# Sixteen more tokens of layer 0 gathered, their expert rows dealt out over the partitions as eight shares a token

## The diff under test

Layer 0's dense part begins 16 tokens later: 192 columns instead of 208, and 48 scatter groups instead of 52. The first 16 tokens of tile 1 are gathered. Their 16 x 128 expert rows are dealt out over the 128 partitions, partition `s * 16 + t` taking share `s` (16 of the 128 picks) of token `t`, so that they need 16 more gathers of `u` and 16 of `v`. `XR` holds the 16 tokens eight times and is later overwritten with the sums of the shares; a matmul with the 0/1 matrix `SUMSEL` adds the eight shares of each token into the bank in which tile 1's dense result is transposed, the dense columns of these tokens being zero. Indices and weights of the shares are moved across partitions by 16 small DMAs from GpSimd. Some buffers change place, and more dots stand between the stages of the picks. Layer 1 is as before.

```diff
@@ -53,23 +53,33 @@
 EARLY_GATES = 3
 
 N0 = TT
-TD = T - N0
+EXTRA = [16, 0]
+SHARES = TT // 16
+SHARE_FROM = 60
+ROWS_OF = [NK + TT // SHARES, NK]
+USES = [2 * n for n in ROWS_OF]
+USED = [0, USES[0]]
+S_COL = [N0 + n for n in EXTRA]
+TD = 192
+QW = 208
 RING = 6
 USES_A_LAYER = 2 * NK
 GRING = 5
 GRP = 4
-TDS = [sum(RP[layer][1:]) for layer in range(DEPTH)]
+TDS = [sum(RP[layer][1:]) - EXTRA[layer] for layer in range(DEPTH)]
+QWS = [sum(RP[layer][1:]) for layer in range(DEPTH)]
+assert max(TDS) == TD and max(QWS) == QW
 GROUPS = [t // GRP for t in TDS]
 GROUPS_TO = [0, GROUPS[0]]
-DOTS_A_STAGE = [2, 1, 1, 2, 1, 2, 1, 1, 2, 1]
-DOTS_A_PICK = sum(DOTS_A_STAGE)
+DOTS_A_STAGE = [[2, 2, 1, 2, 1, 2, 2, 1, 2, 1], [2, 1, 1, 2, 1, 2, 1, 1, 2, 1]]
+DOTS_A_PICK = [sum(n) for n in DOTS_A_STAGE]
 
 EXP_AFTER = [12, 42, 76]
 SL_AFTER = [80, 100]
 SCATTER_FROM = 84
 HOTS = 4
-LONE_DOTS = 13
-DOTS_TO_WEIGH = 6
+LONE_DOTS = [19, 13]
+DOTS_TO_WEIGH = [14, 6]
 NORM_LOAD = 160
 BETWEEN = NK - SCATTER_FROM
 SCATTER_AT = [[SCATTER_FROM + s * BETWEEN // GROUPS[layer] for s in range(GROUPS[layer])] for layer in range(DEPTH)]
@@ -81,11 +91,21 @@
 
 def slots_of(layer, n):
 
-    return 1 if n < RP[layer][1] // GRP else 2
+    return 1 if n < (RP[layer][1] - EXTRA[layer]) // GRP else 2
 
 
 def weighed(layer, b):
     return len([s for s in range(GROUPS[layer]) if SCATTER_AT[layer][s] < b])
+
+
+def share_cols(s):
+
+    return slice(s * SLOTS // SHARES, (s + 1) * SLOTS // SHARES)
+
+
+def add_order(layer):
+
+    return list(range(SLOTS, ROWS_OF[layer])) + list(range(SLOTS))
 
 
 def dots_at(b):
@@ -308,39 +328,41 @@
...
+    EQ = place("hit", [TT, 64, TK], cell=[LNG_AT + 4 * 4 * NCAND])
+    IDX = place("gather_idx", [N0, ROWS_OF[0]], I32, cell=c)
+    G0 = place("gather_g", [N0, ROWS_OF[0]], cell=c)
+    DOTS = place("u_dot_x", [N0, ROWS_OF[0]], cell=c)
+    W0 = place("gather_w", [N0, ROWS_OF[0]], cell=c)
+    IXE = place("extra_idx", [EXTRA[0], SLOTS], I32, cell=c)
+    SUMSEL = place("share_sum", [TT, TT], cell=c)
+    XR = place("x_shared", [TT, D], cell=c)
+    YT = place("y_t", [128, C, QW], cell=[HOT0])
+    WF = place("fox_w_in", [128, 3, C, 512], cell=[RB0])
...
@@ -413,6 +435,7 @@
     act_weighed = sem("act_weighed")
     hot_a_ready, hot_b_ready = sem("hot_a_ready"), sem("hot_b_ready")
     idx_ready, rows_used, dots_gelu = sem("idx_ready"), sem("rows_used"), sem("dots_gelu")
+    x_shared, extra_idx_ready, shared_in = sem("x_shared"), sem("extra_idx_ready"), sem("shared_in")
     row_in = [sem(f"row_in{n}") for n in range(GRING)]
 
     f_in, f_exp, f_u, f_ln, f_ready, c_ready, kc_new = (
@@ -479,7 +502,7 @@
             computed(eng, ("v", layer, C - 1))
 
     def row_use(layer, n):
-        use = layer * 2 * SLOTS + n
+        use = USED[layer] + n
         return use % GRING, use // GRING
 
     block = ctx.enter_context(nc.Block())
@@ -562,6 +585,9 @@
         wf = a["fox_w_in"][0].rearrange("(c p) n -> p c n", p=128)
         sp.dma_start(WFF[:, :, :], wf[:, :, 3 * D:3 * D + H]).then_inc(wff_loaded, 16)
         sp.dma_start(BF[:, :], a["fox_b_f"].rearrange("l h -> h l")).then_inc(wff_loaded, 16)
+        sp.wait_ge(ln_done, 2)
+        for s in range(SHARES):
+            sp.dma_start(XR[s * EXTRA[0]:(s + 1) * EXTRA[0], :], X[0:EXTRA[0], 1, :]).then_inc(x_shared, 16)
         computed(sp, ("q12", 0, 5))
         for use in range(4):
             load_experts(0, use)
@@ -644,16 +670,26 @@
 
         def gather(layer, n):
             slot, turn = row_use(layer, n)
-            if layer * 2 * SLOTS + n >= GRING:
-                g.wait_ge(rows_used, layer * 2 * SLOTS + n - GRING + 1)
-            k = n % SLOTS
-            g.indirect_dma_start(out=ROWS[:, slot, :], out_offset=None, in_=v_rows if n >= SLOTS else u_rows,
+            if USED[layer] + n >= GRING:
+                g.wait_ge(rows_used, USED[layer] + n - GRING + 1)
+            rows = ROWS_OF[layer]
+            k = n if n < rows else add_order(layer)[n - rows]
+            g.indirect_dma_start(out=ROWS[:, slot, :], out_offset=None, in_=u_rows if n < rows else v_rows,
                                  in_offset=bass.IndirectOffsetOnAxis(ap=IDX[:, k:k + 1], axis=0)).then_inc(row_in[slot], 16)
 
         def experts(layer):
             g.wait_ge(idx_ready, 2 * layer + 1)
             computed(g, ("q12", layer, 7))
-            for n in range(2 * SLOTS):
+            for n in range(USES[layer]):
+                if n == SHARE_FROM and not layer:
+                    g.wait_ge(extra_idx_ready, 1)
+                    g.wait_ge(g_ready, 2)
+                    for s in range(SHARES):
+                        rows = slice(s * EXTRA[0], (s + 1) * EXTRA[0])
+                        g.dma_start(IDX[rows, SLOTS:], IXE[:, share_cols(s)]).then_inc(shared_in, 16)
+                        g.dma_start(G0[rows, SLOTS:], SLN[1][0:EXTRA[0], 2, share_cols(s)]).then_inc(shared_in, 16)
+                if n == SLOTS and not layer:
+                    g.wait_ge(shared_in, 2 * 16 * SHARES)
                 if n == SLOTS // 2:
                     g.wait_ge(idx_ready, 2 * layer + 2)
                 gather(layer, n)
@@ -828,7 +864,7 @@
                 name = ("u", layer, b)
                 begin(pe, name)
                 for c in range(C):
-                    last = pe.matmul(ps(name, 128, 0, TDS[layer]), lhsT=EXP[slot][:, c * 128:c * 128 + 128], rhs=XT[:, c, N0:N0 + TDS[layer]],
+                    last = pe.matmul(ps(name, 128, 0, TDS[layer]), lhsT=EXP[slot][:, c * 128:c * 128 + 128], rhs=XT[:, c, S_COL[layer]:S_COL[layer] + TDS[layer]],
                                      start=c == 0, stop=c == C - 1)
                 done(name, last)
                 if b in SL_AFTER:
@@ -864,6 +900,15 @@
                 if b < NK - 1:
                     last.then_inc(v_rows_used, 1)
 
+        def y_with_shares(layer, i, hf):
+            name = ("y", layer, i, hf)
+            pe.wait_ge(ln_done, NT * (2 * layer + 1) + 1)
+            begin(pe, name)
+            pe.matmul(ps(name, TT, 0, 512), lhsT=SUMSEL[:, :], rhs=XR[:, hf * 512:hf * 512 + 512], start=True, stop=False)
+            for q in range(4):
+                last = pe.matmul(ps(name, TT, q * 128, (q + 1) * 128), lhsT=YT[:, 4 * hf + q, 0:TT], rhs=IDENT[:, :], start=False, stop=q == 3)
+            done(name, last)
+
         def experts(layer):
             n = 2 * layer + 1
             x_transposes(n, [0])
@@ -878,7 +923,10 @@
                 for hf in range(2):
                     for c in range(4 * hf, 4 * hf + 4):
                         moved(pe, ("v", layer, c))
-                    transposes(("y", layer, i, hf), [(RP[layer][i], q * 128, YT[:, 4 * hf + q, O[i] - N0:O[i] + RP[layer][i] - N0]) for q in range(4)])
+                    if EXTRA[layer] and i == 1:
+                        y_with_shares(layer, i, hf)
+                    else:
+                        transposes(("y", layer, i, hf), [(RP[layer][i], q * 128, YT[:, 4 * hf + q, O[i] - N0:O[i] + RP[layer][i] - N0]) for q in range(4)])
 
         experts(0)
 
@@ -1084,7 +1132,7 @@
 
         def q_out(layer, kind, j):
             name = ("q" + kind, layer, j)
-            wide = 4 * R[0] if kind == "0" else 2 * TDS[layer]
+            wide = 4 * R[0] if kind == "0" else 2 * QWS[layer]
             out_of(name, QTS[layer][:, j % 4, 0:wide], ps(name, 128, 0, wide))
 
         def s_out(layer, kind, j, tiles):
@@ -1099,9 +1147,10 @@
             name = ("sl", layer, i)
             r = RP[layer][i]
             computed(act, name)
-            cols = slice(O[i] - N0, O[i] + r - N0)
-            act.copy(SLT[:, 0:3, cols], ps(name, 128, 0, 3 * r).rearrange("p (k t) -> p k t", k=3))
-            act.mul(SLT[:, 3:5, cols], ps(name, 128, r, 3 * r).rearrange("p (k t) -> p k t", k=2), -1.0).then_inc(bank_free[at[name][0]], 1)
+            lo = max(O[i], S_COL[layer])
+            cols = slice(lo - S_COL[layer], O[i] + r - S_COL[layer])
+            act.copy(SLT[:, 0:3, cols], ps(name, 128, 0, 3 * r).rearrange("p (k t) -> p k t", k=3)[:, :, lo - O[i]:r])
+            act.mul(SLT[:, 3:5, cols], ps(name, 128, r, 3 * r).rearrange("p (k t) -> p k t", k=2)[:, :, lo - O[i]:r], -1.0).then_inc(bank_free[at[name][0]], 1)
 
         def u_out(layer, b):
             name = ("u", layer, b)
@@ -1159,15 +1208,11 @@
                     lo = SCR_AT - RA0 + i * 4 * 2 * PH * NK
                     if at_byte - 4 * TD <= lo < at_byte:
                         act.wait_ge(sc_ready, layer * NT + i + 1)
-                if at_byte - 4 * TD <= PICK_AT - RA0 < at_byte:
-                    act.wait_ge(slots_found, 2 * NT * (layer + 1))
-                    act.wait_ge(idx_ready, 2 * layer + 2)
-                    act.wait_ge(g_ready, NT * (layer + 1))
                 u_out(layer, b)
                 if b in EXP_AFTER:
                     i = EXP_AFTER.index(b)
                     act.wait_ge(sc_ready, layer * NT + i + 1)
```

(91 more changed lines are left out.)

## What the kernel has to compute

```python
def chunk(xb):
    q = (xb @ w_q).reshape(PEER_CHUNK, PEER_HEADS, D_KEY)
    s1 = jnp.einsum('thc,hkc->thk', q[..., :D_HALF], keys1)
    s2 = jnp.einsum('thc,hkc->thk', q[..., D_HALF:], keys2)
    v1, i1 = lax.top_k(s1, PEER_TOPK)
    v2, i2 = lax.top_k(s2, PEER_TOPK)
    ...
    sc, j = lax.top_k(cand, PEER_TOPK)
    idx = jnp.take_along_axis(cand_idx, j, axis=-1)
    g = jax.nn.softmax(sc, axis=-1)
    act = jax.nn.gelu(jnp.einsum('thkd,td->thk', u[idx], xb))
    w = g * act
    return jnp.einsum('thk,thkd->td', w, v[idx])
```

## The kernel as it stood

| what | value |
|---|---|
| median of 3 | 2166.92 us (2166.36 to 2169.7) |
| profiled execution | 2164.58 us |
| its span | 2162.8 us |
| TensorE busy | 2091.4 us (97%) |
| VectorE busy | 1281.0 us (59%) |
| ScalarE busy | 515.0 us (24%) |
| GpSimd busy | 645.0 us (30%) |
| moved by DMA | 615.06 MB, mean 284 GB/s |

### Its profile

The page is one execution under the profiler, slowest core; times in us unless marked ns, Lnnn a source line. Parts: engine busy times, 40 slices in busy tenths (PEclk is TensorE's granted clock), DMA queues, the critical chain, the costliest instruction groups (busy, mean ns, idle before and its releaser), DMA issues. The chain is left out here.

```text
span 2162.8 us, 30991 instructions
## 1 busy us (share of the span) xinstructions
PE 2091.4 (97%) x11955; PEld 1889.9 (87%) x11955; DVE 1281.0 (59%) x2951; ACT 515.0 (24%) x1489; POOL 645.0 (30%) x592
## 2 busy tenths in 40 slices
PE   7889999999999999998998999999999999999996
PEld 5549999999999999998354554999999999999996
DVE  1537597938996555552103334668885997554456
ACT  1501111139990000000011220111116993000000
POOL 3000243433534333420002200023343565333331
PEclk9999999999999999999998899999999999999998
DMA  7050598988899999994334325059998999999995
GB/s 224 38 219 1 212 374 317 373 301 313 312 317 389 409 409 408 409 358 173 115 127 162 137 79 214 1 202 385 366 373 330 341 335 381 409 409 409 409 409 228
DMA packets 180388, 615.06 MB, mean 284 GB/s; under 512 B 19861, under 2 KB 21909, under 8 KB 179985
## 3 DMA queue, kind: packets, MB, share of 16 engines
q1 hardware_dynamic: 101392, 327.75, 39.6%
q0 software_dynamic: 78848, 285.31, 34.9%
HBM read 608.77 MB, written 4.22 MB: 283 GB/s over the span
## 5 line engine op out<-in xcount | busy, mean ns | idle before, releaser
L831 PE MATMUL bank<-x_transposed,expert_rows 128*128 128x208 f32 (+1 forms) x4096 | 708.0, 333 | 0.0
L860 PE MATMUL bank<-act,expert_rows 128*128 128x208 f32 (+1 forms) x4096 | 693.8, 333 | 3.0 <-DVE act L1573 2.9
L860 PEld LDWEIGHTS bank<-act,expert_rows 128*128 128x128 f32 x4096 | 692.8, 190 | 3.9 <-DVE act L1573 3.2
L831 PEld LDWEIGHTS bank<-x_transposed,expert_rows 128*128 128x128 f32 x4096 | 689.8, 190 | 0.2 <-issue 0.2
L650 POOL DMA_INDIRECT gathered_rows<-peer_u,gather_idx x256 | 343.7, 1343 | 840.2 <-DVE u_dot_x L1516 393.6
L1524 DVE SCALAR_TENSOR_TENSOR x_nat<-gathered_rows,gather_w,x_nat 128x1024 f32<-128x1024 f32 x256 | 328.9, 1285 | 299.8 <-DMA gathered_rows<-peer_v,gather_idx 299.1
L650 POOL DMA_INDIRECT gathered_rows<-peer_v,gather_idx x256 | 247.1, 965 | 378.6 <-DVE x_nat L1524 360.9
L1516 DVE CUSTOM_DVE_ANT_0 gathered_rows<-gathered_rows,x_nat 128x1024 f32<-128x1024 f32 x256 | 306.8, 1219 | 71.5 <-DMA gathered_rows<-peer_u,gather_idx 71.3
L1039 ACT ACTIVATE ln_std<-ln_mean_var 128x1 f32<-128x1 f32 (+2 forms) x12 | 2.4, 204 | 707.9 <-DVE ln_mean_var L1297 707.9
L1129 ACT ACTIVATE hot_b<-hot_b,slots_t 128x128 f32<-128x128 f32 x400 | 164.9, 482 | 3.3
L1115 ACT ACTIVATE act<-bank 128x208 f32<-128x208 f32 (+16 forms) x256 | 76.9, 303 | 363.4 <-PE bank L831 363.4
(11 more groups left out here) (247 smaller groups left out, 1365.8 us busy)
## 6 DMA issues: line engine op xcount, KB each, us to landing
expert_rows<-peer_u_t SPq DMA_DIRECT2D x256, 512.0 KB, 6.5
expert_rows<-peer_v SPq DMA_DIRECT2D x256, 512.0 KB, 8.1
peer_w_q<-peer_w_q SPq DMA_DIRECT2D x8, 2048.0 KB, 17.4
fox_w_in<-fox_w_in SPq DMA_DIRECT2D x6, 2048.0 KB, 7.9
rg_w_in<-rg_w_in SPq DMA_DIRECT2D x4, 2048.0 KB, 18.9
rg_w_out<-rg_w_out SPq DMA_DIRECT2D x1, 4096.0 KB, 12.7
gathered_rows<-peer_u,gather_idx POOLq DMA_INDIRECT x256, 7.8
gathered_rows<-peer_v,gather_idx POOLq DMA_INDIRECT x256, 11.1
```

Of the source, the lines that this page charges most:

```text
L831: last = pe.matmul(ps(name, 128, 0, TDS[layer]), lhsT=EXP[slot][:, c * 128:c * 128 + 128], rhs=XT[:, c, N0:N0 + TDS[layer]], start=c == 0, ...
L860: last = pe.matmul(ps(name, 128, 0, TDS[layer]), lhsT=EXP[slot][:, c * 128:c * 128 + 128], rhs=ACTS[:, b, 0:TDS[layer]], start=b == 0, sto ...
```

## Forecast, written ahead of the run

TensorE was taken to bound layer 0's end, then VectorE and transfers: 20 us gained, less about 6 us stall and 3 us for pause and summing, net 11 to 12 us; 2155 us, range 2142 to 2168.

## On the chip

New time over old: 1.0048, so close to no change.

The changed kernel takes 2176.65 us (median; 2172.6 to 2182.35) against 2166.64 us before: a ratio of 1.0048, 95% interval 1.0038 to 1.0058. It is slower by 10 us.

A forecast was written before the change was run, and what follows sets the result against it.

The forecast's parts named there:

- layer 0's end would pass from TensorE to VectorE: End of layer 0: last add near 985 us, TensorE resuming at 992 us instead of 1012.8, 20 us gained.
- the adds would come 2.56 us apart: Layer 0's adds wait for gathers at full transfers, 409 GB/s; layer 1 showed an add every 2.56 us.
- the next layer's first weights would be sent among the last gathers: End of layer 0: three weight loads sent together start among the last 18 adds, costing up to 12 us.
- The saving on the two loops of dense matmuls: Layer 0's expert loops on TensorE: 0.1751 against 0.1623 us a record, 52 us over 4096 records.
- the danger: Gathers 20 us behind before the scatter, last ones sharing longer with weights: nothing left, 2172 us; slower had chance 0.12.
- when the adds start: Layer 0's adds start about 30 us earlier, near 632 us, reaching about 126 of 144 when TensorE stops.
- a stall of about 6 us: Before layer 0's scatter: VectorE's idle time fills with gathers at full transfer rate, costing about 6 us.
- 24 us of idle time: Before layer 0's scatter: 24 us that VectorE idles were to fill with gathers at full transfer rate.
- The adds left when TensorE stops: End of layer 0: 18 more adds at 1.28 us each take 23 us, plus up to 12 us for weight loads.
- 7 us were put: After layer 0's last add: 7 us of normalisation and copies before TensorE resumes at 992 us.
- the prediction had 3: End of layer 0: 3 us lost to the longer TensorE pause, with lower clock after it, and the summing matmuls.

## Afterwards

### Why the prediction was wrong

**Main cause.** The change turns 48.7 us of saved TensorE time into 59.2 us of gathers, dots, adds and what belongs to them. With the 16 tokens cut from the dense part and not gathered, the kernel takes 2117.46 us; with the gathers, 2176.65 us; before, 2166.64 us. The gathers are not hidden behind TensorE: in the changed kernel the last add of layer 0 ends at 1012.4 us, 30.5 us after TensorE's last `v` block (981.9), and TensorE idles 37.62 us there. Before, VectorE had 44.21 us to spare; its last add comes 49.4 us later, and the difference of 5.2 us is how much later the copies of the dense result begin.

**What held.** The prediction said that layer 0's end would pass from TensorE to VectorE and the transfers, that the adds would come 2.56 us apart beside TensorE, and that the next layer's first weights would be sent among the last gathers. All three are in the trace after: 39 VectorE records in 100 us at 409 GB/s, a last add 30.5 us behind TensorE, and the weights sent at 981.90 us. The saving on the two loops of dense matmuls, put at 52 us, was nearly right too: 708.0 + 693.8 less 681.3 + 669.9 is 50.6 us busy. It also named the danger: gathers 20 us behind before the scatter and a longer sharing with the weights, together 2172 us. That is in the main what happened, but "slower" was given a chance of 0.12 only.

**The step that failed: when the adds start.** They were to start near 632 us, with a stall of about 6 us for the extra dots taken off at the end, so near 638; they started at 653.1 us. The prediction read TensorE's saving of about 30 us in the `u` part as a start that much earlier. Without the extra gathers that is right: the adds then begin at 628.9 us, 29.3 us earlier than before (658.2). The 16 extra gathers of `u` with their dots take 24.3 us of it back, and 6 us had been allowed for them. The scatter began at 484.9 us, as before (485.5): TensorE was ready 16.77 us earlier and waited for VectorE, which had 19 dots to do alone before the scatter instead of 13, fed by gathers about 2.5 us apart, where 24 us of idle time had been counted on. From the start of the adds the sum was nearly right: 144 adds in 359 us against about 353 (632 to 985).

**Moving the dots does not help.** With 14 of these dots moved behind the scatter TensorE no longer waited for it and the `v` blocks began 19.9 us earlier, yet the adds began 14.8 us later, the last one ended 4.5 us later and the kernel took 2184.12 us. So the stall is a symptom of a longer chain of gathers and dots, and not a second cause. The work in a row has a length of its own: 288 gathers and 256 blocks of 0.524 MB are 285 MB, 697 us at 409 GB/s (an estimate from these numbers), and it ran from about 246 to 1012 us. It was below 409 GB/s before the adds, 332 to 338 GB/s from 500 to 610 us, where VectorE was busy 48.68 of 50 and 60.00 of 60 us with the scatter and its dots. The prediction priced the adds at the full rate, and not what stood before them. How much of the 24.3 us is VectorE's own work and how much its waiting for gathers, no run takes apart.

**The last gathers share with the next layer's weights.** The term was put at up to 12 us; holding the weights until the last add gave 7.2 us (2169.49 us). The adds left when TensorE stops were priced at 1.28 us each, VectorE's own rate; the last 11 came 2.15 us apart in the mean, and with the weights held the last 12 still took 1.64 us each. The Trainium skill, in "DMA: Bandwidth & Descriptors", section "Queues, rings and completion order", says that each DMA engine goes round the queues that have work, a packet at a time. The trace agrees in kind, as the adds were closer together without weights in the other queue.

**What was not seen at all: the pitch of `act`.** The constant `TD` also sets how far the rows of `act` lie apart: 768 bytes instead of 832, in both layers, so layer 1 was not left as before in this. VectorE's multiply steps from row to row, and went from 907 to 1099 ns in the mean. That made VectorE late at the end of both scatters (waits of 4.56 and 4.18 us instead of 1.44 and 1.47). With the pitch put to 800 bytes the changed kernel took 2169.96 us, 6.7 us less; with 768 bytes in layer 1 alone the kernel before took 2169.58 us, 3.8 us more. This is where layer 1's loss comes from, and the prediction had no term for that layer.

**The sum.** Between the two profiled executions the forecast gain of 11 to 12 us became a loss of 14.7, a miss of 26 us. The late start of the adds (653.1 against 638) makes 15 of it, the longer stretch of adds 6, and layer 1 with its start 5. The steps after the adds nearly cancel: the copies of the dense result begin 5.6 us after the last add, where 7 us were put, and from them to the next layer's products it takes 23.8 us after (1018.0 to 1041.7) against 19.1 before (1012.8 to 1031.9), 4.7 us where the prediction had 3. Both the shared sum and the clock are in this: the granted clock was 0.50 from 1000 to 1020 us, the lower of its two levels (1.2 GHz), while TensorE idled, and 0.67 in the mean from 1020 to 1040 us; before it was 1.00 and 0.66 there. They were not measured apart. The pitch alone would not have saved the forecast: mended, it gives 2169.96 us, still 0.17% above before. Only with the weights held as well does the kernel come out under before, at 2159.88 us (0.26%), 5 us above the predicted 2155. That this is near the forecast is no confirmation of it, since it had already counted the weights as sharing.

### What to carry to other kernels

Where two engines work side by side and one has slack, moving work across pays only as far as that slack reaches: here 44.21 us, against a last add that came 49.4 us later. Price the whole chain (every transfer of it, at the rate of each stage), and not only its last stage. When a change alters a dimension, list the buffers whose row pitch follows from it, in every layer, and who walks them across the rows.

### What the runs showed of the hardware

The time of VectorE's multiply with a strided float32 operand in SBUF depended on the pitch here: its mean over the shapes of the scatter was 907 ns at 832 bytes, 928 ns at 800 bytes and 1099 ns at 768 bytes; 128x512 took 1107 ns at 832 and 1257 ns at 768 with nothing else changed, one record each. The Trainium skill, in "SBUF — State Buffer", section "Door 1: The DMA port swizzle (why `[64,N]` ≈ `[32,N]`)", says that SBUF is read in lines of 16 bytes and that each access to a new line costs. By that rule the three pitches would cost the same, since each step goes to a new line at all of them. The runs say otherwise, and the measurement decides; that it is the pitch is shown, why 768 bytes are worse is not.
